# A hybrid encoder block on eight cores: readers of TensorE's results two slots later, two query weights kept, quarter loads, roots on VectorE

## The chip, the cores and the metric

The kernel runs on the 8 cores of one Trainium2 chip, all with the same program and different inputs. The metric is the device time of the slowest core in microseconds (us). A core has five engines that run in order, each its own stream: TensorE (PE, with its weight loads as PEld), VectorE (DVE), ScalarE (ACT), GpSimd (POOL) and SyncE (SP). They meet through semaphores. DMA transfers are issued by SP (plain loads) and by POOL (gathers by a list of rows).

## The reference, cut to what matters

One block with D = 1024, 1024 tokens, all float32:

```python
h = rmsnorm(x, norm1_g); proj = h @ w_in
hg = hgrn2(q, f, i, gate)          # 4 heads of 128, gated recurrence in chunks of 64, norm, silu gate
sw = window_attention(q, k, v)     # 8 heads of 64, own chunk and the one before, ALiBi, sinks
x = x + concat(hg, sw) @ w_out
# PEER: 8 heads, two halves of 128 keys each, top 16 of 16 x 16 sums, 16384 experts
q = rmsnorm(x, norm2_g) @ wq
s1, s2 = q1 @ subkeys[:, 0], q2 @ subkeys[:, 1]
idx, gates = top16(top16(s1) + top16(s2)), softmax
x = x + sum_k gelu(h . u[idx_k]) * gate_k * v[idx_k]   # 8 x 16 = 128 experts for each token
out = rmsnorm(x, final_norm_g)
```

Each core owns two chunks of 64 tokens. For the recurrence's state it also computes the blocks of tokens ahead of its chunks.

## The kernel before, in words

A core goes through eight blocks of 128 tokens, numbered 0 to 7. Blocks 0 to 3 lead up to its first chunk, 4 to 7 to its second. For each block TensorE makes the forget projection, `forgets(n)` (L1219), and the values, `values(n)` (L1232), both from the block's scaled input in `xblk`, which has two buffers. `scale_x(n)` (L385 on DVE for blocks 0, 6 and 7, L344 on POOL for the others) multiplies a loaded block by the norm's gain. A block then goes DVE `cap(n)` (L398, reads the result of `forgets(n)`), ACT `exps(n)` (L869 to L871), DVE `keys_and_forget(n)` (L410 to L414), ACT `log_forget(n)` (L877), PE `suffix(n)` (L1247, L1252), ACT `decay_suffix(n)` (L885), DVE `add_to_later(n)` (L429) and `decayed_keys(n)` (L419), PE `state_step(n)` (L1264). Per chunk and head there are level sums, decays and scores (`level_sums`, `decayed`, `level_scores`, `weights`, L1391 to L1402 on PE, L469 to L478 on DVE).

The expert part works on one chunk of 64 tokens after the other. A slot takes one expert for each of the 64 tokens and each of two heads, 128 rows of `peer_uv`; there are 64 slots for a chunk, 128 in all: POOL gathers 128 rows of 8 KB, 1 MB, into one of 7 ring buffers (L357); DVE forms the dot product (L648); ACT applies GELU, multiplies by the gate and makes a diagonal matrix (L1005, L1008, L1011); PE multiplies it with the v half and adds it up in PSUM (L1506). Gather n may start when slot n - 7 is done on PE, as the buffer is then free. A unit is 16 slots. There are eight units, 0 to 3 for the first chunk and 4 to 7 for the second; a unit's 16 rows come from `peer_queries(k)` on PE (L1469, with 2 MB of query weights), `peer_turned(k)`, `peer_scores(k)` (L1477, L1488) and a chain of 16 steps on DVE (`chosen(k, lo, hi)`, L542 to L580, whose step 14 signals `rows`); `choose(k, 15)` finishes the gates. Unit k + 1 must be chosen before gather 16 (k + 1) can start.

Slots 0 to 51 run while the second chunk's blocks 4 to 7 are computed. The order of every engine is written out by hand in one long list for each engine: a call such as `slot(28)` or `forgets(7, 0, 2)` stands where the engine is to execute it, and an engine that waits holds all that is behind it in its list.

The query weights of unit k are quarter QUARTER[k] of `peer_wq`. Two units of different chunks may use the same quarter: before, unit 4 uses what unit 3 has loaded; the other seven units each load 2 MB, and 256 KB of sub keys.

ACT has one table for exponentials and logarithms and another for GELU, and `exps_and_logs()` (L1014) switches to the first; the next GELU (L1005) switches back. The inverse roots of the norms come from an Ln and an Exp on ACT (L959, L960, L969, L970) and one Newton step on DVE (`inverse_root`, L120 to L125).

Of the kernel before, what the change touches and what calls it, by code (L numbers as in the profile page):

```python
# [6 lines left out]
P = 128  # L7
# [11 lines left out]
HG = 4  # L19
# [11 lines left out]
LN_SCALE = 2.0 ** -52  # L31
NEG = -3.0e38
# [10 lines left out]
QUARTER = [0, 1, 2, 3, 3, 0, 1, 2]  # L43
KEYS = [0, 1, 0, 1, 1, 0, 1, 0]
# [82 lines left out]

def build(nc, a):
    with ExitStack() as ctx:
# [66 lines left out]
        wq_of = [wq_a, w_gate, w_gate, w_gate, w_gate, wzi[:, 0], wzi[:, 1], w_gate]  # L196
# [18 lines left out]
        B_PART, B_SWKV, B_QT, B_KT, B_TR, B_SC, B_PT, B_OT = (4, 0), (5, 1), (6, 5), (7, 5), (7, 2), (4, 2), (7, 2), (5, 3)  # L215
# [3 lines left out]
        L = {n: sem(n) for n in ("g1_in wz0_in wz1_in wi0_in wi1_in lb_in q_in gate_in swq_in swkv_in tables_in sink_in alibi_in "  # L219
# [13 lines left out]
        def _(sp):  # L233
# [22 lines left out]
            def keys_in(unit):  # L256
                load(skT[:, KEYS[unit]], a["subkeysT"][:, 4 * QUARTER[unit]:4 * QUARTER[unit] + 4], sk_in[unit])
# [3 lines left out]
            half_in(0, "z", 0)  # L261
            half_in(0, "z", 1)
            squares_input(0)
            x_block(1)
            half_in(1, "i", 0)
            half_in(1, "i", 1)
# [50 lines left out]
            sp.wait_ge(S["q_ps"], 3)  # L317
# [57 lines left out]
        def _(dve):  # L375
# [85 lines left out]
            def decayed(g, h):  # L461
# [7 lines left out]
                v.tensor_tensor(qb[:, h], qT[:, h], dec[:, LEVELS], ALU.mult)  # L469
                v.tensor_tensor(ke, dec[:, 0:LEVELS], kT[:, h].unsqueeze(1).broadcast_to([P, LEVELS, T]), ALU.mult)  # L470
# [9 lines left out]
            def outputs(g):  # L480
# [32 lines left out]
            def inverse_norm(k, where):  # L513
# [205 lines left out]
            slots(0, 5)  # L719
            cap(4)  # L720
            chosen(1, 0, 2)
            slot(5)
            chosen(1, 2, 5)
            slot(6)
            chosen(1, 5, 8)
            slot(7)
            window_scores(1)
            slot(8)
            chosen(1, 8, 11)
            slot(9)  # L730
            chosen(1, 11, 15)
            slot(10)
            keys_and_forget(4)
            slot(11)
            window_probs(1)
            slot(12)
            cap(5)
            slot(13)
            choose(1, 15)
            slot(14)  # L740
            keys_and_forget(5)
            slots(15, 17)
            scale_x(6)
            slot(17)
            decayed_keys(4)
            decayed(1, 0)
            slot(18)
            add_to_later(5)
            slot(19)
            weights(1, 0)  # L750
            slot(20)
            chosen(2, 0, 3)
            slot(21)
            chosen(2, 3, 6)
            slot(22)
            chosen(2, 6, 9)
# [4 lines left out]
            chosen(2, 9, 12)  # L761
            slot(25)
            chosen(2, 12, 15)
            cap(6)
            slot(26)
# [1002 lines left out]
```

## Time and profile before

| what | value |
|---|---|
| median of 3 runs | 622.18 us (620.49 to 634.23) |
| profiled execution: its own time | 619.96 us |
| its span, first to last instruction, slowest core (core 4) | 618.1 us |
| spans of the eight cores | 609.2 to 618.1 us |
| PE, DVE, ACT, POOL busy | 461.0, 333.6, 229.9, 154.1 us |
| DMA moved | 178.01 MB, 134.23 MB of it gathers |

The profile's page gives the busy time of each engine, then the span in 40 equal slices of 15.45 us: a digit is the busy share of a slice in tenths, the line DMA is the mean busy share of the core's 16 DMA engines, and GB/s what they moved. Idle time of an engine that does not bound the kernel costs nothing. All rows below are of core 4. Times in them count from the span's start; the profiled execution's own time is 1.9 us longer than its span.

### The profile page before, as it was taken

How to read it: one execution, taken by the hardware profiler on the slowest of the kernel's cores; microseconds unless marked ns; L12 is line 12 of the kernel's file. 1: busy time of each engine (PE TensorE's matmuls, PEld its weight loads, DVE VectorE, ACT ScalarE, POOL GpSimd, SP SyncE). 2: the span in 40 equal slices, each digit the busy share in tenths (PEclk: the TensorE clock that was granted, in tenths of full speed). 3: DMA queues.
4: the chain of work that ended last, by engine and by line, in shares of the span. 5: the costliest groups of instructions: out<-in, count | busy, mean ns of one | idle time of the engine just before them, and what ended most of it. 6: DMA issues, size and time to landing. Idle time of an engine off the chain costs nothing.

```text
span 618.1 us, 5621 instructions; the slowest of 8 cores (609.2 to 618.1 us)
## 1 busy us (share of the span) xinstructions
PE 461.0 (75%) x1822; PEld 173.1 (28%) x1822; DVE 333.6 (54%) x785; ACT 229.9 (37%) x600; POOL 154.1 (25%) x137
## 2 busy tenths in 40 slices
PE   3999999998787998796898873755664675646563
PEld 1444644545232342232234331211120021000000
DVE  1463176438179659733776445657537536643342
ACT  0425242133225655515535542434432422332223
POOL 0100201104222422221233321252433234333310
PEclk9989999999967999897998887685696576575566
DMA  7999851036999999997789999999999999999991
GB/s 244 332 332 345 253 188 35 34 110 251 313 298 342 319 353 332 342 328 245 224 261 315 323 309 362 343 297 341 334 337 328 344 344 333 339 342 332 326 344 46
DMA packets 26668, 178.01 MB, mean 288 GB/s; under 512 B 3920, under 2 KB 4048, under 8 KB 8208
## 3 DMA queue, kind: packets, MB, share of 16 engines
q0 software_dynamic: 18432, 134.23, 64.9%
q1 hardware_dynamic: 8208, 43.44, 21.1%
q8 instruction: 14, 0.23, 0.2%
q14 instruction: 14, 0.11, 0.1%
HBM read 177.13 MB, written 0.52 MB: 287 GB/s over the span
## 4 chain that ended last, share of the span: by engine, by line
DMA 37%; PE 31%; DVE 14%; ACT 11%; issue 3%; POOL 1%; SPq 1%; DVEq 0%; POOLq 0%; ACTq 0%
DMA wq_a<-peer_uv,rows 17%; DMA pool<-peer_uv,rows 17%; PE ps L1506 8%; PE ps L1219 4%; PE ps L1232 4%; DMA lb<-hg_lb_logits 3%; DVE pool L648 3%; PE ps L1469 3%; DVE wq_a L648 2%; PE ps L1315 2%; ACT L1014 2%; ACT diag L1011 2%; ACT L1005 1%; ACT wts L1008 1%; PE ps L1247 1%
## 5 line engine op out<-in xcount | busy, mean ns | idle before, releaser
L1506 PE MATMUL ps<-pool,diag 128*64 128x512 f32 x360 | 133.9, 833 | 93.7 <-ACT diag L1011 93.5
L357 POOL DMA_INDIRECT pool<-peer_uv,rows x90 | 102.9, 1143 | 216.3 <-PE ps L1506 213.5
L1005 ACT ACTIVATE dots<-dots 128x1 f32<-128x1 f32 x128 | 25.9, 202 | 210.2 <-DVE pool L648 144.4
L648 DVE SCALAR_TENSOR_TENSOR pool<-pool,xblk 128x1024 f32<-128x1024 f32 x45 | 55.1, 1225 | 66.8 <-DMA pool<-peer_uv,rows 66.8
L1506 PE MATMUL ps<-wq_a,diag 128*64 128x512 f32 x152 | 57.2, 839 | 38.4 <-ACT diag L1011 37.9
L1219 PE MATMUL ps<-wzi,xblk 128*128 128x512 f32 x128 | 65.4, 652 | 13.4 <-DMA wzi<-w_z 10.2
L1506 PEld LDWEIGHTS ps<-pool,diag 128*64 128x64 f32 x360 | 22.3, 167 | 182.5 <-ACT diag L1011 169.2
L648 DVE SCALAR_TENSOR_TENSOR pool<-pool,h 128x1024 f32<-128x1024 f32 x45 | 54.9, 1224 | 29.7 <-DMA pool<-peer_uv,rows 29.1
L1232 PE MATMUL ps<-wzi,xblk 128*128 128x512 f32 x128 | 63.8, 636 | 0.0
L357 POOL DMA_INDIRECT wq_a<-peer_uv,rows x37 | 40.0, 1082 | 89.6 <-PE ps L1506 80.2
L1011 ACT ACTIVATE diag<-tables,wts 128x64 f32<-128x64 f32 x128 | 44.5, 348 | 4.2
L1008 ACT ACTIVATE wts<-gates,dots 128x1 f32<-128x1 f32 x128 | 37.7, 294 | 4.2
L1219 PEld LDWEIGHTS ps<-wzi,xblk 128*128 128x128 f32 x128 | 24.7, 206 | 49.0 <-issue 45.4
L648 DVE SCALAR_TENSOR_TENSOR wq_a<-wq_a,xblk 128x1024 f32<-128x1024 f32 x19 | 23.3, 1225 | 27.6 <-DMA wq_a<-peer_uv,rows 27.5
L344 POOL TENSOR_TENSOR xblk<-xblk,g1c 128x1024 f32<-128x1024 f32 x5 | 9.9, 1988 | 109.9 <-DMA xblk<-xT 109.9
L1232 PEld LDWEIGHTS ps<-wzi,xblk 128*128 128x128 f32 x128 | 24.1, 201 | 31.7 <-issue 30.6
L1506 PEld LDWEIGHTS ps<-wq_a,diag 128*64 128x64 f32 x152 | 9.8, 170 | 77.4 <-ACT diag L1011 74.0
L648 DVE SCALAR_TENSOR_TENSOR wq_a<-wq_a,h 128x1024 f32<-128x1024 f32 x19 | 23.2, 1222 | 8.9 <-DMA wq_a<-peer_uv,rows 8.7
L1005 ACT ACT_TABLE_LOAD x17 | 21.8, 1283 | 0.3
L1469 PE MATMUL ps<-pool,hT 128*64 128x256 f32 x160 | 19.4, 398 | 0.0
L398 DVE TENSOR_SCALAR ez<-ps,stat 128x512 f32<-128x512 f32 x8 | 6.0, 749 | 24.9 <-PE ps L1219 24.7
L1014 ACT ACT_TABLE_LOAD x13 | 16.7, 1283 | 0.2
(244 smaller groups left out, 547.0 us busy)
## 6 DMA issues: line engine op xcount, KB each, us to landing
pool<-w_query SPq DMA_DIRECT2D x4, 2048.0 KB, 14.8
xblk<-xT SPq DMA_DIRECT2D x8, 512.0 KB, 4.0
wout<-x SPq DMA_DIRECT2D x8, 512.0 KB, 26.1
wout<-w_out SPq DMA_DIRECT2D x1, 4096.0 KB, 18.4
wzi<-w_query SPq DMA_DIRECT2D x2, 2048.0 KB, 14.7
wzi<-w_z SPq DMA_DIRECT2D x2, 1024.0 KB, 10.2
wzi<-w_i SPq DMA_DIRECT2D x2, 1024.0 KB, 17.4
pool<-w_q SPq DMA_DIRECT2D x1, 2048.0 KB, 24.3
```

What stands on the lines that cost most here:

```text
L344: nc.gpsimd.tensor_tensor(x, x, g1c[:].unsqueeze(2).broadcast_to([P, DC, P]), ALU.mult).then_inc(S["xp"], 1)
L357: pool.indirect_dma_start(rings[s % RING], None, a["peer_uv"], bass.IndirectOffsetOnAxis(ap=at, axis=0)).then_inc(uv_in[s % RING], 16)
L648: v.scalar_tensor_tensor(u[n % RING], u[n % RING], 1.0, h2[g], ALU.mult, ALU.mult, accum_out=dots[:, n:n + 1]).then_inc(S["dot"], 1)
L1005: s.step(f(dots[:, n:n + 1], dots[:, n:n + 1], ACT.Gelu))
L1008: s.step(f(wts[:, n % DIAGS:n % DIAGS + 1], gates[:, k, at:at + 1], ACT.Copy, scale=dots[:, n:n + 1]))
L1011: f(diag[:, n % DIAGS], pair[:, 0:T], ACT.Copy, scale=wts[:, n % DIAGS:n % DIAGS + 1]).then_inc(S["diag"], 1)
L1014: nc.scalar.preload_act_table_set("natural_log_exp_and_others")
L1219: done = mm(bank(B_Z), x2[:, XBUF[n], c, :], wzi[:, 0, c, :], start=(c == 0), stop=(c == DC - 1))
L1232: done = mm(bank(B_I), x2[:, XBUF[n], c, :], wzi[:, 1, c, :], start=(c == 0), stop=(c == DC - 1))
L1315: mm(bank(B_PART[g])[0:T], own[:, c, :], w_q[:, c, :], start=(c == 0), stop=(c == DC - 1))
L1469: done = mm(bank(B_Q)[par * T:(par + 1) * T, 0:2 * P], hT[:, cc, half, :], wq_of[k][:, half * HC + cc, par * 2 * P:(par + 1) * 2 * P], sta ...
L1506: done = mm(bank(B_ACC[g])[half * T:(half + 1) * T], diag[:, n % DIAGS], vr[n % RING][:, half * HW:(half + 1) * HW], start=(m == 0), stop= ...
```

## The change

1. **Order.** PE's, DVE's and ACT's lists for slots 0 to 50 are written anew. An instruction that reads a result of PE now stands mostly one to three slots behind the matmuls that make it. Unit 2 is chosen somewhat later than before, unit 3 much later: `peer_queries(3)` stands after slot 37 on PE instead of slot 28, and the last step of unit 3's choice after slot 44 on DVE instead of slot 40.
2. **Query weights.** Units 4 and 5 use the quarters 2 and 3 that units 2 and 3 have loaded (quarter 3 goes to `wzi`, once `forgets(7)` is done with it). One load of 2 MB and one of 256 KB go.
3. **Quarter loads.** The first projections' weights come in four loads of 512 KB each instead of two of 1 MB.
4. **Roots.** Of the second chunk's norms and the first chunk's final norm, the inverse root is made on DVE alone: two integer and float operations on the bits for a start, then three Newton steps. That leaves out three of ACT's switches to the table of exponentials.
5. **First chunk.** `total_decays(0)` (8 matmul records of L1282, one Exp) goes; the same values are copied on DVE from what is already there, one column for each head.
6. **Turning.** Keys, queries and outputs are turned with `tr` (PE's transpose) instead of a product with the identity.
7. Banks and waits to suit: the window's turned probabilities use PSUM bank 3 in the second chunk.

```diff
-QUARTER = [0, 1, 2, 3, 3, 0, 1, 2]
-KEYS = [0, 1, 0, 1, 1, 0, 1, 0]
+QUARTER = [0, 1, 2, 3, 2, 3, 0, 1]
+def own_inverse_root(nc, s, r, x, tmp):
+    bits, start = tmp.bitcast(U32), r.bitcast(U32)
+    s.step(nc.vector.tensor_scalar(bits, x.bitcast(U32), 1, None, ALU.logical_shift_right))
+    s.step(nc.vector.tensor_scalar(start, bits, -1.0, ROOT_START, ALU.mult, ALU.add))
+    for _ in range(3):
+        inverse_root(nc, s, r, x, tmp)
-        wq_of = [wq_a, w_gate, w_gate, w_gate, w_gate, wzi[:, 0], wzi[:, 1], w_gate]
+        wq_of = [wq_a, w_gate, w_gate, wzi[:, 0], w_gate, wzi[:, 0], wzi[:, 1], w_gate]
+            def projection_in(k, part):
+                for n in range(DC // 2):
+                    cs = slice(2 * n, 2 * n + 2)
+                    load(wzi[:, k, cs], a["w_" + part][:, cs], L[f"w{part}{n}_in"])
-            sp.wait_ge(S["q_ps"], 3)
+            sp.wait_ge(S["z"], BLOCKS)
             queries_in(3)
-            queries_in(5)
             queries_in(6)
-            sp.wait_ge(S["s_ps"], 3)
-            keys_in(5)
...
+                if g == 0:
+                    v.tensor_copy(btot[:, h:h + 1], dec[:, LEVELS, T - 1:T])
...
-                    done = mm(bank(B_QT[g])[:, h * T:(h + 1) * T], qg[0:T, h * P:(h + 1) * P], ident[0:T, 0:T], start=True, stop=True)
+                    done = tr(bank(B_QT[g])[:, h * T:(h + 1) * T], qg[0:T, h * P:(h + 1) * P], ident[0:T, 0:T])
...
 # DVE, slots 25 to 34
-            cap(6)
             slot(26)
+            cap(6)
             weights(1, 1)
-            slot(27)
+            slots(27, 29)
+            keys_and_forget(6)
+            slot(29)
             choose(2, 15)
-            scale_x(7)
-            slot(28)
-            keys_and_forget(6)
-            slots(29, 32)
+            slots(30, 32)
             cap(7)
             slot(32)
-            chosen(3, 0, 3)
-            slot(33)
+            decayed(1, 2)
+            slots(33, 35)
             add_to_later(6)
```

The places that matter most, as each engine's order stands. DVE between slots 27 and 32 before; L648 is a slot's dot product (28, 29, then 30 and 31), L385 scales block 7, L410 to L414 are `keys_and_forget(6)`, L398 is `cap(7)`:

```order
L639 RECIPROCAL zsum<-zsum 128x1
L640 TENSOR_SCALAR gates<-gates,zsum 128x16
L385 TENSOR_TENSOR xblk<-xblk,g1c 128x512 x2
L648 SCALAR_TENSOR_TENSOR wq_a,dots<-wq_a,h 128x1024
L410 SCALAR_TENSOR_TENSOR ff<-ez,rz 128x512
L411 SCALAR_TENSOR_TENSOR kk<-ff,rz 128x512
L412 TENSOR_TENSOR kk<-kk,lb 128x512
L413 TENSOR_TENSOR ff<-ez,kk 128x512
L414 TENSOR_TENSOR ff<-ff,lb 128x512
L648 SCALAR_TENSOR_TENSOR wq_a,dots<-wq_a,h 128x1024
L648 SCALAR_TENSOR_TENSOR pool,dots<-pool,h 128x1024 x2
L398 TENSOR_SCALAR ez<-ps,stat 128x512
```

DVE between slots 25 and 29 in the change; L663 is the dot product (26, 27, 28), L390 scales block 7, L403 is `cap(6)`, L415 to L419 are `keys_and_forget(6)`:

```order
L390 TENSOR_TENSOR xblk<-xblk,g1c 128x512 x2
L663 SCALAR_TENSOR_TENSOR pool,dots<-pool,h 128x1024
L403 TENSOR_SCALAR ez<-ps,stat 128x512
L484 TENSOR_TENSOR pick<-ps,levels 64x448
L485 TENSOR_REDUCE attn<-pick 64x64
L663 SCALAR_TENSOR_TENSOR pool,dots<-pool,h 128x1024
L663 SCALAR_TENSOR_TENSOR wq_a,dots<-wq_a,h 128x1024
L415 SCALAR_TENSOR_TENSOR ff<-ez,rz 128x512
L416 SCALAR_TENSOR_TENSOR kk<-ff,rz 128x512
L417 TENSOR_TENSOR kk<-kk,lb 128x512
L418 TENSOR_TENSOR ff<-ez,kk 128x512
L419 TENSOR_TENSOR ff<-ff,lb 128x512
```

Block 7 is scaled ahead of slot 26 instead of behind slot 27 and a wait for ACT's `gates`; `cap(6)` stands one slot later than before; `cap(7)` keeps its place behind slot 31.

PE behind slot 26 before; L1506 is a slot (27 to 31), L1219 `forgets(7)` in four pieces, L1469 `peer_queries(3)`, L1477 and L1488 the rest of unit 3's scores:

```order
L1219 MATMUL ps<-wzi,xblk 128x512 x2
L1506 MATMUL ps<-pool,diag 64x512 x2
L1219 MATMUL ps<-wzi,xblk 128x512 x2
L1506 MATMUL ps<-wq_a,diag 64x512 x2
L1469 MATMUL ps<-pool,hT 64x256 x16
L1506 MATMUL ps<-wq_a,diag 64x512 x2
L1219 MATMUL ps<-wzi,xblk 128x512 x2
L1506 MATMUL ps<-pool,diag 64x512 x2
L1477 MATMUL ps<-tables,qn 128x128 x2
L1219 MATMUL ps<-wzi,xblk 128x512 x2
L1506 MATMUL ps<-pool,diag 64x512 x2
L1488 MATMUL ps<-skT,qnT 64x128 x4
```

PE behind slot 26 in the change; L1502 is a slot (27 to 31), L1387 level sums, L1219 `forgets(7)`, L1232 the first two pieces of `values(6)`:

```order
L1219 MATMUL ps<-wzi,xblk 128x512 x2
L1502 MATMUL ps<-pool,diag 64x512 x2
L1387 MATMUL ps<-levels,ffo 128x448
L1219 MATMUL ps<-wzi,xblk 128x512 x2
L1502 MATMUL ps<-wq_a,diag 64x512 x2
L1219 MATMUL ps<-wzi,xblk 128x512 x2
L1502 MATMUL ps<-wq_a,diag 64x512 x2
L1219 MATMUL ps<-wzi,xblk 128x512 x2
L1502 MATMUL ps<-pool,diag 64x512 x2
L1232 MATMUL ps<-wzi,xblk 128x512 x2
L1502 MATMUL ps<-pool,diag 64x512 x2
L1232 MATMUL ps<-wzi,xblk 128x512 x2
```

`forgets(7)` now ends behind slot 29 instead of slot 30, with nothing of unit 3 between; so between it and `cap(7)`, behind slot 31 on DVE, lie two slots instead of one.

DVE at the end of unit 3's choice, in the change; L663 is slot 44, L595 writes the rows that gather 48 needs:

```order
L567 MAX best<-rest 128x8
L570 MAX_INDEX besti<-best,rest 128x8
L574 TENSOR_TENSOR gates<-best 128x16
L581 TENSOR_SCALAR c<-besti 128x16
L582 TENSOR_SCALAR c<-besti 128x16
L584 CAST c12f<-c 128x32
L663 SCALAR_TENSOR_TENSOR pool,dots<-pool,h 128x1024
L586 TENSOR_TENSOR rest<-c12f,iota 128x512
L589 TENSOR_TENSOR rest<-rest,i12f 128x512
L592 TENSOR_REDUCE e<-rest 128x32
L594 SCALAR_TENSOR_TENSOR rowf<-e 128x16
L595 CAST rows<-rowf 128x16
```

Before, the same last step stood between slots 40 and 41; gather 48's buffer is free when slot 41 is done on PE.

## Rows read from the trace of the kernel before

**Rows 1.** The page: DMA busy tenths and GB/s of the 40 slices.

```profile
DMA  7999851036999999997789999999999999999991
GB/s 244 332 332 345 253 188 35 34 110 251 313 298 342 319 353 332 342 328 245 224 261 315 323 309 362 343 297 341 334 337 328 344 344 333 339 342 332 326 344 46
```

**Rows 2.** Stretches (from:to, length, busy us of PE, PEld, DVE, ACT, POOL; clock; DMA share; GB/s).

```profile
200.00:245.00 45.00, 43.25 (x193) 17.08 (x192) 31.93 (x75) 26.27 (x60) 15.36 (x13) 0.99 0.98 335
245.00:275.00 30.00, 24.10 (x100) 9.57 (x101) 19.13 (x38) 11.03 (x29) 7.63 (x7) 0.89 0.99 338
275.00:335.00 60.00, 47.77 (x165) 16.98 (x163) 37.23 (x86) 28.41 (x65) 15.60 (x15) 0.90 0.80 256
335.00:365.00 30.00, 24.28 (x110) 10.61 (x110) 13.68 (x32) 14.69 (x40) 9.22 (x8) 0.85 0.99 315
500.00:550.00 50.00, 30.03 (x106) 7.10 (x102) 28.04 (x70) 17.65 (x57) 18.34 (x17) 0.68 0.99 340
```

**Rows 3.** DMA issues: engine, count, KB each, us from issue to landing.

```profile
pool<-w_query SPq DMA_DIRECT2D x4, 2048.0 KB, 14.8
xblk<-xT SPq DMA_DIRECT2D x8, 512.0 KB, 4.0
wzi<-w_z SPq DMA_DIRECT2D x2, 1024.0 KB, 10.2
...
pool<-peer_uv,rows POOLq DMA_INDIRECT x90, 17.4
...
wq_a<-peer_uv,lead_row POOLq DMA_INDIRECT x1, 8.7
```

**Rows 4.** The chain that ended last, its start (start, us, what).

```profile
6.71 19.17 DMA lb<-hg_lb_logits
...
38.65 1.10 PE ps L1292 x8
...
41.16 1.79 PE ps L1282 x8
...
66.99 1.03 PE ps L1302 x8
```

**Rows 5.** PE's timeline, turns and slots (start, us, work; bracket: idle before, releaser).

```profile
275.95 1.08 PE L1506 MATMUL ps<-pool,diag 128*64 128x512 f32 x4
333.76 1.98 PE L1506 MATMUL ps<-pool,diag 128*64 128x512 f32 x4
357.80 0.66 PE L1450 MATMUL ps<-tables,rz 128*128 128x128 f32 x4
384.25 1.98 PE L1506 MATMUL ps<-wq_a,diag 128*64 128x512 f32 x4 [7.55 <-ACT diag L1011]
608.91 1.72 PE L1506 MATMUL ps<-wq_a,diag 128*64 128x512 f32 x4 [0.47 <-ACT diag L1011]
```

**Rows 6.** The stops between 256 and 296 us, timelines of PE, ACT and DVE.

```profile
259.52 3.78 PE L1219 MATMUL ps<-wzi,xblk 128*128 128x512 f32 x4 [3.26 <-DVE xblk L385]
268.12 3.62 PE L1469 MATMUL ps<-pool,hT 128*64 128x256 f32 x32
271.80 0.37 ACT L976 COPY qn<-ps 128x256 f32<-128x256 f32 x1 [10.24 <-PE ps L1469]
279.16 0.75 DVE L398 TENSOR_SCALAR ez<-ps,stat 128x512 f32<-128x512 f32 x1 [10.58 <-PE ps L1219]
287.42 1.97 PE L1506 MATMUL ps<-pool,diag 128*64 128x512 f32 x4 [5.91 <-ACT diag L1011]
293.13 0.69 DVE L429 TENSOR_TENSOR acc<-acc,ff 128x512 f32<-128x512 f32 x1 [8.57 <-PE ps L1252]
```

**Rows 7.** DVE's timeline at a choosing step and a root; ACT's group of table loads.

```profile
248.18 0.69 DVE L574 TENSOR_TENSOR rest<-rest,i12f 128x512 f32<-128x512 f32 x1
344.99 0.16 DVE L122 TENSOR_TENSOR ostat<-ostat 64x4 f32<-64x4 f32 x1 [1.74 <-ACT ostat L960]
L1005 ACT ACT_TABLE_LOAD x17 | 21.8, 1283 | 0.3
```

More of the change, by code:

```diff
@@ L1038, in _ @@
             decay_suffix(0)
-            total_decays(0)
             values(1)
@@ L1100, in _ @@
             gate_exps(1)
+            slot(11)
+            peer_queries(2)
+            slot(12)
+            keys_turned(1)
             slot(13)
-            values(4)
+            peer_turned(2)
+            slot(14)
             probs_turned(1)
-            slots(14, 16)
-            peer_queries(2)
-            slot(16)
+            slot(15)
             exps_and_logs()
@@ L1110, in _ @@
             log_forget(5)
+            slot(16)
+            peer_scores(2)
+            slot(17)
+            values(4)
             window_mixed(1)
-            slot(17)
-            peer_turned(2)
-            slots(18, 20)
-            peer_scores(2)
+            slots(18, 23)
             values(5)
-            slots(20, 23)
             exps_and_logs()
@@ L1120, in _ @@
             level_decays(1, 1)
-            slots(23, 27)
+            slots(23, 28)
             exps_and_logs()
@@ L1124, in _ @@
             gate_exps(2)
-            slots(27, 29)
-            peer_queries(3)
-            slots(29, 31)
-            peer_turned(3)
-            slot(31)
-            peer_scores(3)
+            slots(28, 32)
             exps_and_logs()
@@ L1140, in _ @@
             values(6)
-            slots(37, 41)
+            slots(37, 39)
+            peer_queries(3)
+            slot(39)
             exps_and_logs()
@@ L1144, in _ @@
             level_decays(1, 3)
-            gate_exps(3)
-            slots(41, 44)
-            values(7)
-            slot(44)
-            exps_and_logs()
-            total_decays(1)
-            slots(45, 47)
+            peer_turned(3)
+            slots(40, 42)
+            peer_scores(3)
+            slot(42)
+            values(7)
+            slots(43, 45)
+            exps_and_logs()
+            total_decays()
+            gate_exps(3)
+            slots(45, 48)
             output_squares(1)
-            slot(47)
-            exps_and_logs()
-            output_root(1)
             slots(48, 51)
             x_squares(1)
-            slot(51)
-            exps_and_logs()
-            x_root(1)
-            slot(52)
+            slots(51, 53)
             peer_queries(4)
@@ L1291, in keys_turned @@
                 for h in range(HG):
[L1292 removed]
+                    done = tr(bank(B_KT[g])[:, h * T:(h + 1) * T], kk[OWN, h * P:(h + 1) * P], ident[OWN, OWN])
                 done.then_inc(S["KT"], 1)
@@ L1519, in _ @@
             suffix(0)
-            total_decays(0)
             values(1, HC, DC)
@@ L1576, in _ @@
             forgets(4, 6, DC)
-            slot(4)
-            queries_turned(1)
-            window_turned(1)
-            slot(5)
+            slots(4, 6)
+            window_scores(1)
             forgets(5, 0, 2)
             slot(6)
-            window_scores(1)
             forgets(5, 2, 4)
```

272 lines of the change are left out of this document (131 added, 141 removed).

## The prediction

> **What bounds the kernel now.** I read the 40 slices first. Up to slice 6 the DMA engines are busy, in slices 6 to 8 they rest, and from slice 9 (139 us) on they are nearly full to the end, at some 340 GB/s, with one hole at slices 18 to 20 (245, 224 and 261 GB/s) [rows 1]. The second view is the table of stretches: at 500 to 550 us the DMA share is 0.99 at 340 GB/s while PE is busy 30.03 of 50 us; at 200 to 275 us the share is 0.98 and 0.99; at 275 to 335 us it is only 0.80 [rows 2]. So the gathers bound the kernel from 139 us on: 1.048 MB a slot by 340 GB/s is 3.08 us, and from slot 56 (384.25 us) to slot 127 (608.91 us) 71 slots take 224.7 us, 3.16 each [rows 5]. What pays in that part is less traffic, or a filled hole. The hole is (1 - 0.80) x 60 = 12.0 us of DMA time.
>
> The third view is the timelines at the hole. PE waits 3.26 us for block 7's scaling, then does `peer_queries(3)` for 3.62 us; ACT stands 10.24 us at the reader of those queries, DVE 10.58 us at `cap(7)`, the reader of `forgets(7)`; then PE waits 5.91 us for ACT, and DVE 8.57 us at `add_to_later(6)`, which may write only when `suffix(6)` has read [rows 6]. While an engine waits for PE, the next dot products and diagonals stand behind it in its list, no ring buffer comes free, and POOL can issue no gather.
>
> The fourth is the chain's start. The load of the logits ends at 25.88 us, and from 38.65 us the chain runs through PE [rows 4]. The first gathers are issued after that chain, so what is cut from it starts the gathers sooner.
>
> **The change part by part**, against the profiled execution's own 619.96 us. That is 0.36% under the median of the runs shown.
>
> *Start.* `total_decays(0)` takes 1.79 us of the chain and goes. Three groups of four turnings as products (1.10 us for keys, 1.03 us for queries, outputs alike) become transposes [rows 4]; four of those of 128 columns take 0.66 us [rows 5], so I take 0.4 us off each, 1.2 in all (bounds 0 and 2.0). The four small copies on DVE that replace the decays cost at most 0.16 us each [rows 7], mostly beside PE; I put 0.2 us. Sum: 1.8 + 1.2 - 0.2 = 2.8 us sooner. The Trainium skill ("TensorE: Matmul & The Clock Gate", Terms) has the transpose mode four times faster for float32, which would make 2.4 us of the 1.2; the trace's 0.66 us for four, though each has twice the columns, does not show so much.
>
> *Quarters.* PE may begin on the first 512 KB, but the chain's start is the logits' load, behind the same number of bytes. I take 0; PE's earlier start could give up to 1.9 us (two chunks of matmuls fewer behind the last load; two took 3.78 us at the low clock [rows 6], half of that at the full one), extra issue work on SP could cost 1.
>
> *Query weights.* 2 MB and 256 KB go, 2.36 MB by 340 GB/s [rows 2, 3]: 6.9 us. Before, the loads for units 5 and 6 went out together at 331 us, into a stretch with a share of 0.99 [rows 2], so this is time that bounds. If PE set the pace in that stretch, it would be half.
>
> *The hole.* Four edits bear on it. Block 7 is scaled ahead of slot 26, so the 3.26 us wait of PE goes; `peer_queries(3)` leaves this place, and with it ACT's 10.24 us; `forgets(7)` ends one slot earlier, which takes DVE's 10.58 us; `decayed(1, 2)` and slots 33 and 34 stand ahead of `add_to_later(6)`, which takes the 8.57 us [rows 6]. ACT's block between slots 31 and 32 stays, so most of the 5.91 us wait of PE stays too, with some slow clock behind it. Late next is PE itself. From slot 30 (275.95) to slot 44 (333.76) is 57.8 us [rows 5]. There PE is busy 47.77 of 60 us [rows 2], so 46.0, and `peer_queries(3)` with its turning and scores moves in: 3.62 [rows 6] and some 1.1, in all 50.7. DMA needs 14 x 3.08 = 43.1 us there and the load of unit 3's weights, which moves in too, 6.9: 50.0. So 7.1 us can be saved in this piece and up to 6.9 in the one before, which the load leaves, but no more than the hole's 12.0. I take 7, about half of the 14, as PE would otherwise have to run without a gap; bounds 0 and 12.
>
> *Unit 3's late choice.* The new wait. Gather 48 may start when slot 41 is done on PE, but its rows now come when DVE has done slot 44 and the last steps of the choice. If the gathers bound, then as DVE takes up slot 44 the gathers 45 to 47 are under way, 9.2 us of work. DVE needs 1.2 us for the dot, some 2.4 for three steps of 0.69 [rows 7] and two short ones, POOL 1.1 to issue; an unhindered gather lands in 8.7 us [rows 3], 3.1 of them data, so 5.6 of lead. 1.2 + 2.4 + 1.1 + 5.6 - 9.2 = 1.1 us of empty DMA. I take 1.1; the worst is below.
>
> *Nothing.* ACT loses three pairs of table loads of 1.28 us [rows 7], 7.7 us. One pair stood at slot 68, where the DMA engines are full anyway. DVE gets 14 operations of some 0.2 us with gaps for the outputs' root, 2.8 us, where it spent 1.74 us waiting for ACT and 0.8 on four operations [rows 7]. The seven gathers in flight, landing a median of 17.4 us after issue [rows 3], cover both. If that cover were gone, each root would cost 0.3 us more or less. The readers of units 1 and 2 and of blocks 4 to 6 move where the share was already 0.98 and more.
>
> Sum: 619.96 - 2.8 - 0 - 6.9 - 7 + 1.1 = 604.3. The profiled execution is 2.2 us under the median of its runs, and the new one may stand so too: I say **605**.
>
> **The rivals.**
>
> *The whole hole fills* and the late choice hides behind the load for unit 6: 619.96 - 2.8 - 6.9 - 12 = 598. For: two independent stops go. Against: PE at 50.7 us needs every gap. Chance 0.09.
>
> *PE sets the pace.* From 200 to 365 us it is busy 43.25 + 24.10 + 47.77 + 24.28 = 139.4 of 165 us [rows 2]. If its waits only move, the hole gives nothing net and the load saved gives half: 619.96 - 2.8 - 3.5 = 614. For: at 200 to 245 us PE is busy 43.25 of 45. Against: there the DMA share was 0.98 all the same. Chance 0.18.
>
> *The readers' places do not do what they should*: as many waits as before, with other names, while the loads do go: 619.96 - 2.8 - 6.9 = 610. For: PE still waits for ACT's block before slot 32, and `level_sums(1, 3)` stands right behind the slot whose `weights(1, 2)` it needs. Chance 0.13.
>
> *Slower: the ring runs dry at gather 48.* The case decides if DVE comes to slot 44 with 45, 46 and 47 already landed, that is if PE has held the ring back. Then the DMA engines have nothing for the 9.2 us of the three gathers, and the 10.3 us above until the first bytes of gather 48: up to 19.4 us. With the hole not gained, as PE then sets the pace: 604.3 - 1.1 + 7 + 19.4 = 630, slower than before. For: rows for gather 48 came before slot 41 till now, and unit 3's weights are loaded late. Against: three gathers in flight are nearly enough, and the weights for unit 6 go out at just that time. Chance 0.07, 0.03 of it over 2%.
>
> *The small loads cost at the start.* A block of 512 KB lands in 4.0 us [rows 3], where 340 GB/s would give 1.5: 2.5 us fixed. Four more loads with nothing beside them would put the logits 10 us later: 615. Against: 1 MB in the queue landed in 10.2 us [rows 3] with full engines around it. The Trainium skill ("DMA: Bandwidth & Descriptors", Measured) asks for DMAs of at least 1 MiB for 75% of the peak, which speaks against this edit; no row here shows such a loss in a filled queue. Chance 0.03.
>
> **How the numbers follow.** My forecast has 0.50, with a range of its own from 599 to 611. About 2% is what a measurement of this kernel can tell from no change; 2% under 622.18 is 609.7. Faster by more: 0.09, nine tenths of 0.50 and 0.06 of the 0.13 at the edge, 0.60. Slower by more: 0.03, and 0.01 for what I have not seen: 0.04. The rest 0.36. The range goes from 595 (the whole hole, and PE's 1.9 us from the quarters, and 1 for a quick run) to 617 (PE's pace, and the small loads); the slower case and the tails are left out.
>
> **What would show it.** Right: `total_decays(0)` gone and the first gather some 3 us sooner; MB moved 175.6 instead of 178.0; no DVE wait over 5 us at `cap(7)` or `add_to_later(6)`; the DMA share from 275 to 335 us at 0.9 or more. Unit 3: POOL waits for `rows` before gather 48, and the DMA share behind it dips by about 1 us. Wrong: a new wait of DVE or ACT of 5 us or more between slots 10 and 50; PE busy over 0.95 of its time there with DMA below 0.9; a POOL wait for `rows` over 10 us; the logits landing later than 27 us.

## The result, and the profile after

The changed kernel's profiled execution takes **604.56 us**, forecast 605. The median of its four runs is 616.29 us (604.56 to 619.25), but in three of them the cores of one die ran at a lower clock, and every ratio given here leaves such runs out, while medians and ranges keep them. From 604.56 and a fifth time of 605.03 the change takes 0.9734 of the time of the kernel before, with a 95% interval of 0.9674 to 0.9793, so it is faster by 2.1 to 3.3%. Timed again in the experiments on another chip it has 603.44 us (601.18 to 605.77), ratio 0.9692 [0.9652, 0.9732].

The page of the changed kernel, DMA busy tenths and GB/s in 40 slices of 15.07 us, to be held against [rows 1], and its bytes:

```profile
span 602.7 us, 5569 instructions; the slowest of 8 cores (593.2 to 602.7 us)
...
DMA  7999871117999999999996999999999999999991
GB/s 229 312 319 322 277 279 35 36 41 250 310 338 301 333 341 331 342 339 333 341 321 209 319 339 302 347 360 314 340 337 340 340 332 341 337 339 335 332 334 32
DMA packets 26956, 175.65 MB, mean 291 GB/s; under 512 B 3952, under 2 KB 4080, under 8 KB 9136
```

Before, three slices were low (245, 224 and 261 GB/s). Now slices 18 and 19 are full, and one deep dip stands at slice 21 (209 GB/s, 316 to 331 us). The old hole is closed (it began with slice 18, at 278 us), and a narrower one has opened at 316 us. The table of stretches (from:to, length, busy us of PE, PEld, DVE, ACT, POOL; clock; DMA share; GB/s), against [rows 2]:

```profile
200.00:245.00 45.00, 42.62 (x153) 15.03 (x154) 33.05 (x79) 22.25 (x59) 14.62 (x12) 0.92 0.99 337
245.00:275.00 30.00, 27.35 (x93) 9.33 (x93) 21.09 (x38) 17.85 (x40) 11.16 (x9) 1.00 1.00 338
275.00:305.00 30.00, 27.04 (x116) 11.49 (x115) 17.30 (x30) 14.77 (x34) 9.16 (x8) 0.94 1.00 336
305.00:335.00 30.00, 22.77 (x110) 10.45 (x106) 20.73 (x60) 11.09 (x36) 10.14 (x8) 0.89 0.80 264
275.00:335.00 60.00, 49.81 (x222) 21.94 (x220) 38.03 (x90) 25.86 (x70) 19.30 (x16) 0.91 0.90 300
335.00:365.00 30.00, 21.73 (x136) 9.42 (x136) 21.29 (x72) 9.62 (x32) 10.38 (x9) 0.88 0.99 332
```

At 275 to 305 us no DMA time is empty, at 305 to 335 us (1 - 0.80) x 30 = 6.0 us. As a mean of the eight cores, 275 to 335 us had 13.3 us of empty DMA time before and has 5.0 now. That stretch in the timelines of POOL, DVE and PE (start, us, work; bracket: idle before, and what ended it):

```profile
305.82 0.94 POOL L362 DMA_INDIRECT pool<-peer_uv,rows  x1 [2.20 <-PE ps L1502]
322.24 1.67 POOL L362 DMA_INDIRECT pool<-peer_uv,rows  x1 [15.49 <-PE ps L1502]
324.22 1.80 POOL L362 DMA_INDIRECT wq_a<-peer_uv,rows  x1 [0.31 <-issue]
326.32 1.99 POOL L362 DMA_INDIRECT wq_a<-peer_uv,rows  x1 [0.30 <-issue]
```

```profile
307.62 0.49 DVE L557 MAX8 v<-ss 128x8 f32<-128x128 f32 x2 [3.20 <-ACT ss L999]
...
310.50 1.22 DVE L663 SCALAR_TENSOR_TENSOR wq_a<-wq_a,h 128x1024 f32<-128x1024 f32 x1
...
315.31 1.22 DVE L663 SCALAR_TENSOR_TENSOR wq_a<-wq_a,h 128x1024 f32<-128x1024 f32 x1
...
318.27 1.23 DVE L663 SCALAR_TENSOR_TENSOR pool<-pool,h 128x1024 f32<-128x1024 f32 x1
...
321.80 0.17 DVE L595 CAST rows<-rowf 128x16 uint32<-128x16 f32 x1
321.88 1.22 DVE L663 SCALAR_TENSOR_TENSOR pool<-pool,h 128x1024 f32<-128x1024 f32 x1
```

```profile
306.45 0.59 PE L1502 MATMUL ps<-pool,diag 128*64 128x512 f32 x1
...
306.63 1.02 PE L1502 MATMUL ps<-pool,diag 128*64 128x512 f32 x3
...
312.72 1.35 PE L1502 MATMUL ps<-wq_a,diag 128*64 128x512 f32 x4 [3.16 <-ACT diag L1021]
```

POOL issues gather 47 at 305.82 and then nothing for 15.49 us. PE had done slot 41, whose buffer gather 48 needs, before 308 us (306.45 and 306.63), so the buffer is not the reason, though the bracket names PE. The rows of unit 3 are written at 321.80, and gather 48 leaves at 322.24; after it a row of gathers goes out with gaps of 0.3 us, since their buffers had come free meanwhile. On the other seven cores, and on seven of eight in the repeat below, the same row has `<-DVE rows` in its bracket; the wait is 15.2 to 15.6 us on all of them. DVE waits 3.20 us for the copy of unit 3's scores; between 307.62 and the rows it has one unbroken queue: the whole of unit 3's choice, `weights(1, 3)`, and the dots of slots 42, 43 and 44 (310.50, 315.31, 318.27). The stretch between, by engine, and the DMA view of 300 to 330 us in 40 slices of 0.75 us:

```profile
307.60:322.00 14.40, 9.66 (x25) 3.93 (x24) 13.62 (x44) 3.16 (x11) 0.00 (x0) 0.76 0.62 209
```

```profile
DMA  9899998989999989899863100000098996999999
GB/s 350 306 350 328 306 317 295 382 306 404 339 339 371 284 339 360 328 350 339 284 273 142 55 22 11 0 0 0 0 350 350 350 306 284 459 415 360 251 273 229
```

DVE is busy 13.62 of 14.40 us, POOL not at all. The transfers run out from about 315 us on and are at nothing from 319 to 322 us; the seven buffers' reserve was used up. It is not gather 48 that ends the hole: the engines move 350 GB/s again from 321.75 us, before gather 48 is issued at 322.24. What they move is the 2 MB of unit 6's query weights, which SP issues once `values(7)` is done:

```profile
319.53 0.33 SPq L244 DMA_DIRECT2D wzi<-w_query  x1
```

The start, from the chain of waits, against [rows 4], and the first gathers on POOL (core 6 of after; before's were issued at 141.48 and 146.98):

```profile
9.19 18.57 DMA lb<-hg_lb_logits
48.87 16.80 DMA xblk<-xT
```

```profile
140.62 1.11 POOL L362 DMA_INDIRECT wq_a<-peer_uv,lead_row  x1 [20.59 <-DVE lead_row L604]
146.12 0.94 POOL L362 DMA_INDIRECT wq_a<-peer_uv,rows  x1 [4.39 <-DVE rows L595]
```

The logits are issued at 9.19 instead of 6.71 and land at 27.76 instead of 25.88. The gathers start 0.9 us sooner on the slowest core of each kernel (6 now, 4 before), not 2.8, and as a mean of the eight cores no sooner at all (140.06 against 139.94).

On these two cores the time from the first gather to the end of the span shrinks from 476.6 to 462.1 us, 14.5 us. The parts: 2.36 MB less, 6.9; empty DMA at 275 to 335 us 12.0 before and 6.0 now, 6.0; shares of 0.99 and 1.00 for 0.98 and 0.99 at 200 to 275 us, 0.8. That is 13.7; with the 0.9 at the start it leaves 0.8 of the spans' 15.4 us without a place. By the means of the eight cores (spans 614.0 and 598.2 us) it is 6.9 for the bytes and 8.3 for the empty time, 15.2 of 15.8.

### The profile page after: what moved, and what is told of

Same layout as the page of the kernel before. It is cut to its first block, busy times and chain, and to the rows that moved or that the text cites. A ratio compares the mean times of both kernels' runs of the same rounds, so it can differ in the third digit from the quotient of the medians.

```text
span 602.7 us, 5569 instructions; the slowest of 8 cores (593.2 to 602.7 us)
## 1 busy us (share of the span) xinstructions
PE 458.4 (76%) x1790; PEld 168.8 (28%) x1790; DVE 339.3 (56%) x815; ACT 220.6 (37%) x587; POOL 152.9 (25%) x137
## 2 busy tenths in 40 slices
DMA packets 26956, 175.65 MB, mean 291 GB/s; under 512 B 3952, under 2 KB 4080, under 8 KB 9136
## 4 chain that ended last, share of the span: by engine, by line
DMA 40%; PE 29%; DVE 14%; ACT 10%; issue 3%; SPq 1%; POOL 0%; DVEq 0%; POOLq 0%; ACTq 0%
DMA pool<-peer_uv,rows 22%; DMA wq_a<-peer_uv,rows 12%; PE ps L1502 8%; PE ps L1219 4%; PE ps L1232 4%; DMA lb<-hg_lb_logits 3%; DVE pool L663 3%; DMA xblk<-xT 3%; PE ps L1465 3%; PE ps L1437 2%; DVE wq_a L663 2%; ACT diag L1021 1%; ACT wts L1018 1%; SPq L244 1%; ACT L1015 1%
## 5 line engine op out<-in xcount | busy, mean ns | idle before, releaser
L1502 PE MATMUL ps<-pool,diag 128*64 128x512 f32 x360 | 136.6, 843 | 75.5 <-ACT diag L1021 75.4
L362 POOL DMA_INDIRECT pool<-peer_uv,rows x90 | 98.9, 1099 | 199.7 <-PE ps L1502 195.4
L663 DVE SCALAR_TENSOR_TENSOR pool<-pool,xblk 128x1024 f32<-128x1024 f32 x45 | 55.2, 1227 | 66.5 <-DMA pool<-peer_uv,rows 66.4
L1502 PE MATMUL ps<-wq_a,diag 128*64 128x512 f32 x152 | 55.8, 822 | 43.1 <-ACT diag L1021 43.1
L1219 PE MATMUL ps<-wzi,xblk 128*128 128x512 f32 x128 | 64.8, 647 | 10.4 <-DMA wzi<-w_z 10.3
L663 DVE SCALAR_TENSOR_TENSOR pool<-pool,h 128x1024 f32<-128x1024 f32 x45 | 54.6, 1222 | 30.3 <-DMA pool<-peer_uv,rows 29.9
L1502 PEld LDWEIGHTS ps<-pool,diag 128*64 128x64 f32 x360 | 23.2, 169 | 165.9 <-ACT diag L1021 156.5
L362 POOL DMA_INDIRECT wq_a<-peer_uv,rows x37 | 43.1, 1166 | 91.7 <-PE ps L1502 74.7
L1232 PE MATMUL ps<-wzi,xblk 128*128 128x512 f32 x128 | 64.2, 639 | 0.0
L663 DVE SCALAR_TENSOR_TENSOR wq_a<-wq_a,xblk 128x1024 f32<-128x1024 f32 x19 | 23.3, 1225 | 26.0 <-DMA wq_a<-peer_uv,rows 25.9
L1219 PEld LDWEIGHTS ps<-wzi,xblk 128*128 128x128 f32 x128 | 24.7, 205 | 44.7 <-issue 44.3
L1232 PEld LDWEIGHTS ps<-wzi,xblk 128*128 128x128 f32 x128 | 24.1, 202 | 33.8 <-issue 33.2
L1502 PEld LDWEIGHTS ps<-wq_a,diag 128*64 128x64 f32 x152 | 9.2, 165 | 84.2 <-ACT diag L1021 80.7
L663 DVE SCALAR_TENSOR_TENSOR wq_a<-wq_a,h 128x1024 f32<-128x1024 f32 x19 | 23.2, 1223 | 8.5 <-DMA wq_a<-peer_uv,rows 8.3
L1465 PE MATMUL ps<-pool,hT 128*64 128x256 f32 x128 | 15.6, 398 | 0.0
L1311 PE MATMUL ps<-pool,xblk 128*64 128x512 f32 x32 | 14.8, 598 | 0.0
L1312 PE MATMUL ps<-pool,xblk 128*64 128x512 f32 x32 | 14.8, 598 | 0.0
## 6 DMA issues: line engine op xcount, KB each, us to landing
wzi<-w_z SPq DMA_DIRECT2D x4, 512.0 KB, 10.2
wzi<-w_i SPq DMA_DIRECT2D x4, 512.0 KB, 15.2
```

The source lines that it names most:

```text
L362: pool.indirect_dma_start(rings[s % RING], None, a["peer_uv"], bass.IndirectOffsetOnAxis(ap=at, axis=0)).then_inc(uv_in[s % RING], 16)
L663: v.scalar_tensor_tensor(u[n % RING], u[n % RING], 1.0, h2[g], ALU.mult, ALU.mult, accum_out=dots[:, n:n + 1]).then_inc(S["dot"], 1)
L1219: done = mm(bank(B_Z), x2[:, XBUF[n], c, :], wzi[:, 0, c, :], start=(c == 0), stop=(c == DC - 1))
L1232: done = mm(bank(B_I), x2[:, XBUF[n], c, :], wzi[:, 1, c, :], start=(c == 0), stop=(c == DC - 1))
L1311: mm(bank(B_PART[g])[0:T], own[:, c, :], w_q[:, c, :], start=(c == 0), stop=(c == DC - 1))
L1312: done = mm(bank(B_PART[g])[OWN], own[:, c, :], w_gate[:, c, :], start=(c == 0), stop=(c == DC - 1))
```

## The experiments

My theory after the result: the readers' new places and the early scaling fill the old hole, the load saved counts in full, and the late choice of unit 3 opens the new hole, since DVE comes to slot 44 with gathers 45 to 47 landed. Rivals: the dip is PE's or the ring's doing and would stand there with early rows too; the loads gave nothing, or it was unit 3's load, moved to 267 us, that filled the old hole; the quarters cost time at the start; the roots took or gave some.

The first four share a chip and runs of the kernel before (623.32 us).

**The changed kernel again**, as the base.

> The changed kernel again, so that the others have it beside them on the same chip. Fast runs at 604 to 606 us, ratio 0.973 to 0.979 to the kernel before. In its profile the empty DMA time around gather 48 is 5 to 6 us again, and POOL waits about 15 us for the rows of unit 3.

603.44 us, 0.9692 [0.9652, 0.9732]. POOL stands again, 5 us later in time:

```profile
327.72 1.67 POOL L362 DMA_INDIRECT pool<-peer_uv,rows  x1 [15.59 <-DVE rows L595]
```

**Halves instead of quarters.**

```diff
-                for n in range(DC // 2):
-                    cs = slice(2 * n, 2 * n + 2)
+                for n in range(2):
+                    cs = slice(n * HC, (n + 1) * HC)
```

> Undoes one part: the first projections' weights come in two loads of 1 MB again, all else as changed. Theory (four more issues on SP put the logits' load later, 27.76 us instead of 25.88 us, and the gathers' start moves with it): logits land at 25.9 to 26.3 us, first gather 1 to 2 us sooner, total 603. Rival (the chain at 50 to 66 us runs over the load of block 2's input, which the logits do not set): logits sooner, first gather the same within 0.4 us, total the same, 605.

603.22 us, 0.9689 [0.9651, 0.9727]: no difference, as the rival had it. As a mean of the eight cores DVE first uses the logits at 25.24 us instead of 27.10, and the lead gather (the first, ahead of slot 0's rows) is issued at 139.60 instead of 140.76. So the quarters cost 1.9 us at the logits; the 1 us at the gathers is within what two executions differ by (below), and the end does not show it within some 3 us either way. The Trainium skill ("DMA: Bandwidth & Descriptors", Measured) asks for DMAs of 1 MiB and more; the 512 KB loads did make the logits later here, but by 1.9 us and not by the 10 of my rival.

**Unit 5's weights and sub keys loaded once more.**

```diff
+            sp.wait_ge(S["q_ps"], 4)
+            queries_in(5)
             queries_in(6)
+            sp.wait_ge(S["s_ps"], 4)
+            keys_in(5)
```

> Doubles one suspected cost: the changed kernel loads quarter 3 of the query weights and its sub keys once more for unit 5 (2.36 MB, after unit 3 has used them). Theory (DMA bytes bound from 139 us on): 6.9 us more, 611 to 612. Rival (PE sets the pace up to slot 51 and hides half of it, or the load falls into the hole before gather 48): 0 to 3.5 us more, 605 to 608.

611.6 us (610.67 to 629.12), 0.9825 [0.978, 0.987]: 8.2 us more than the base by the medians, 8.3 by the ratios with 3.7 either way, where 6.9 is the bytes' own time. The load takes its full time. It does not deepen the hole by an amount that shows: as a mean of the eight cores 5.9 us are empty at 275 to 335 us, and 5.8 in the base.

**Unit 3 two slots earlier.** On PE `peer_queries(3)` moves from behind slot 37 to ahead of slot 36, its turning and scores follow by slots 36 and 37; ACT's readers with them; and on DVE the choice begins two slots earlier and its last step comes ahead of slot 44 instead of behind it (calls that stand one below the other are joined here):

```diff
 DVE
-slots(39, 41), decayed_keys(7), decayed(1, 3)
-slot(41), chosen(3, 0, 4), slot(42), weights(1, 3), chosen(3, 4, 7)
-slot(43), chosen(3, 7, 11), slot(44), chosen(3, 11, 15), slot(45)
+slot(39), chosen(3, 0, 3), slot(40), decayed_keys(7), decayed(1, 3)
+slot(41), chosen(3, 3, 7), slot(42), weights(1, 3), chosen(3, 7, 10)
+slot(43), chosen(3, 10, 15), slots(44, 46)
```

> Changes one thing in the changed kernel's order: unit 3's queries stand behind slot 35 on PE instead of slot 37, their turning and scores behind suffix(7) and slot 37, the readers on ACT and the choice on DVE follow, the last step of the choice behind slot 43 instead of slot 44. Theory (the late choice leaves the DMA engines empty for 5 to 6 us before gather 48): the hole shrinks to 0 to 3 us, total 600 to 602. Rival (the hole comes from PE and ACT being behind, whatever unit 3 does): hole and total stay, 604 to 606. Other rival: a wait for the weights of unit 3 or for DVE's new place takes back what is gained.

597.63 us (596.03 to 599.92), 0.9599 [0.9565, 0.9632]: **5.8 us under the base**, and below the 600 to 602 that I expected. The GB/s of the 40 slices, the stretch, and POOL at gather 48:

```profile
GB/s 228 345 328 349 240 262 35 36 1 230 305 313 329 335 337 342 338 338 329 334 336 333 336 343 350 344 291 337 325 338 339 338 342 338 330 338 339 332 332 35
```

```profile
275.00:335.00 60.00, 49.12 (x228) 19.80 (x228) 42.27 (x107) 27.39 (x74) 19.30 (x17) 0.97 0.98 334
```

```profile
314.36 1.67 POOL L362 DMA_INDIRECT pool<-peer_uv,rows  x1 [9.27 <-DVE rows L595]
```

The dip is gone. POOL still waits 9.27 us for the rows (9.6 to 9.8 on the other cores), and it costs nothing: gathers in flight bridge it. So a wait of 9.3 us is covered and one of 15.5 costs 6.0 us of empty DMA. In both kernels SP issues the 2 MB for unit 6 some 2.6 us ahead of gather 48 (311.84 and 314.36 us here), so neither figure is that of the ring of buffers alone.

The next four share another chip and runs of the kernel before (621.15 us).

**The change without its saved load.**

```diff
-QUARTER = [0, 1, 2, 3, 2, 3, 0, 1]
+QUARTER = [0, 1, 2, 3, 3, 0, 1, 2]
-            sp.wait_ge(S["z"], BLOCKS)
+            sp.wait_ge(S["q_ps"], 3)
             queries_in(3)
...
+            queries_in(5)
             queries_in(6)
```

> The changed kernel's order with the loads of the kernel before: quarter 3 loaded to the gate's place as soon as unit 2's queries are done and kept for unit 4, units 5 and 6 loaded after block 7's values. It tells the order's gain from the load's. Theory (the load saved is worth the 8.2 us that loading it again cost): 611 to 613, with the hole before gather 48 partly filled by the loads for units 5 and 6. Rival (the order brings nearly everything, 15 us and more): 604 to 607.

614.15 us (612.99 to 616.04), 0.9891 [0.9862, 0.9919], above the 611 to 613 that I expected. All the rest of the change is worth 7.0 us, and the loads then 9.4 by the run with the roots on ACT beside it (604.74), more than the 6.9 of their bytes. Its stretches:

```profile
275.00:305.00 30.00, 24.75 (x99) 10.39 (x100) 17.58 (x29) 12.00 (x29) 7.07 (x6) 0.83 1.00 325
305.00:335.00 30.00, 24.95 (x94) 10.34 (x88) 21.64 (x62) 15.19 (x39) 8.11 (x7) 0.77 0.66 233
275.00:335.00 60.00, 49.71 (x189) 20.73 (x188) 39.22 (x91) 27.19 (x68) 15.18 (x13) 0.80 0.83 279
```

The old hole's place is full (1.00) although unit 3's weights are loaded early again, so it was the order that closed it and not the load moved into it. The new hole is larger: 10.2 us of empty DMA on this core, and 7.9 as a mean of the eight cores, against 5.0 and 5.8 in the two executions of the change and 6.6 with the roots on ACT. That can account for the 2.5 us that the loads are worth beyond their bytes; why the hole grows was not looked into further.

**Gathers 48 to 63 without the wait for unit 3's rows.**

```diff
-                elif s % TOPK == 0:
+                elif s % TOPK == 0 and s != 3 * TOPK:
-rows[:, s // TOPK, ...]
+rows[:, 2 if s // TOPK == 3 else s // TOPK, ...]
```

> Takes away one wait: gathers 48 to 63 use the rows of unit 2, so POOL waits for no choice of unit 3 (these 16 slots fetch other experts than they should; the work is the same). Theory (the wait for unit 3's rows empties the DMA engines): hole 0 to 1.5 us, 4 to 6 us faster than the changed kernel, 598 to 600. Rival (DVE, held by the choice, is what delays slots 42 to 44 and so the buffers): 603 to 605.

In this kernel the 16 slots of unit 3 fetch unit 2's experts again, so its output is not that of the reference; the number of gathers and their bytes are the same. 597.49 us (596.38 to 598.27), 0.9621 [0.9596, 0.9647]: 7.2 us under the run with the roots on ACT beside it, 4.4 under the base by the ratios, where I expected 4 to 6. Taking this one wait away gives what the earlier choice gives:

```profile
275.00:335.00 60.00, 50.43 (x221) 22.21 (x221) 40.91 (x95) 28.95 (x78) 18.37 (x17) 0.91 0.98 333
```

The clock (0.91) and PE's busy time are those of the changed kernel, and the DMA share goes from 0.90 to 0.98. That speaks against PE as the cause of the dip. A gain from fetching the same rows twice does not show: the engines move 333 GB/s here and 334 with unit 3 early.

**The roots back on ACT**, with their switches of table.

```diff
-                if g == 0:
-                    dve.wait_ge(S["ors"], 1)
-                    inverse_root(...)
-                else:
-                    own_inverse_root(...)
+                dve.wait_ge(S["ors"], g + 1)
+                inverse_root(...)
```

> Undoes one part: the roots of the second chunk's norms and of the first final norm are made on ACT again, with its three switches of table. Theory (they lie beside the gathers): the same within 1 us, 603 to 605. Rival (each switch delays a slot that the ring can't hide just behind the hole at gather 48): 606 to 609.

604.74 us (601.63 to 619.04), 0.9734 [0.9701, 0.9767]: equal to the change's 0.9734 of the first timing, above the base's 0.9692 with intervals that overlap. An effect of the roots is not resolved; the difference of the medians is 1.3 us across two chips, and by the ratios 2.6 with some 3 either way.

**One edit alone, in the kernel before: block 7 scaled ahead of slot 26.**

```diff
 DVE
-choose(2, 15), scale_x(7)
+choose(2, 15)
-chosen(2, 12, 15), cap(6), slot(26)
+chosen(2, 12, 15), scale_x(7), cap(6), slot(26)
```

> The kernel before with one move: DVE scales block 7 ahead of cap(6) and slot 26 instead of behind slot 27 and the wait for unit 2's gates. Theory (the hole of 12 us comes from the whole chain of readers that stand too near, this is one link): PE's wait of 3.3 us ahead of forgets(7) goes, the hole shrinks by 2 to 4 us, 617 to 620. Rival (this link starts the whole hole): 610 to 613. Other rival (no use, the next wait takes it): 621 to 623.

617.15 us (615.07 to 617.91), 0.9931 [0.9906, 0.9956]: 4.0 us from moving one operation, as expected. The share at 275 to 335 us is 0.85 on the slowest core, where it was 0.80:

```profile
275.00:335.00 60.00, 47.22 (x173) 18.34 (x175) 39.19 (x93) 30.37 (x70) 18.21 (x15) 0.89 0.85 278
```

As a mean of the eight cores 8.7 us are empty instead of 13.3, which is 4.6 us and fits the total. The rest of the old hole needs the readers' new places or the absence of `peer_queries(3)`, which I did not separate.

The last four share that chip and later runs of the kernel before (620.8 us). Three build on the better version, and three look at the start.

**Unit 3 early, again.**

> The version with unit 3 earlier once more, beside the next two on the same chip: ratio 0.957 to 0.963 to the kernel before, 596 to 598 us.

597.37 us, 0.9603 [0.9565, 0.964]. It repeats.

**The same, with block 2's input loaded ahead of the last four inputs of the squares.**

```diff
+            sp.wait_ge(S["i"], 2)
+            x_block(2)
             for k in range(4, BLOCKS):
                 squares_input(k)
-            sp.wait_ge(S["i"], 2)
-            x_block(2)
```

> The version with unit 3 earlier, and block 2's input is put on SP's queue ahead of the inputs of the last four squares (2 MB). Theory (block 2's input, scaled at 61 to 67 us and landing behind those 2 MB, holds PE's first chunk, and the start's cuts are lost in that wait): block 2 scaled 3 to 6 us sooner, first gather 1.5 to 3 us sooner, total 594 to 596. Rival (the squares' inputs, now later, hold ACT or the output weights as long): the same or 1 us slower.

597.45 us, 0.962 [0.9589, 0.965]; I had expected 594 to 596. Block 2 is scaled at 57.65 us instead of 63.66 (mean of the cores), the lead gather leaves at 139.98 instead of 140.45, and the total is the same. The longest DMA pieces of the chain at the start, 48.87 to 65.67 us for this input, were not what held the first gather.

**That and halves.**

> As the one before, with the first weights in two loads of 1 MB each again. Theory (with block 2's wait gone the logits' load sets the start, so the 1.9 us of the quarter loads show): 1 to 2 us faster than with quarters, 593 to 595. Rival (no effect, as without block 2's move): the same within 0.5 us.

597.73 us (595.21 to 603.57), 0.9626 [0.9577, 0.9675]. The lead gather leaves at 137.93, 2 us sooner than in the version before; the gain of 1 to 2 us that I expected of the total is not there, but as the interval is 3 us wide on each side it is not excluded either.

**The changed kernel with the old start**: `total_decays(0)` and its Exp, and products with the identity instead of transposes; DVE's four copies of the decays go.

```diff
+            total_decays(0)
...
-done = tr(bank(B_KT[g])..., ident[OWN, OWN])
+done = mm(bank(B_KT[g])..., ident[OWN, OWN], start=True, stop=True)
```

> The changed kernel with the start's edits undone: total_decays(0) on PE and ACT, and keys, queries and outputs turned by a product with the identity. Theory (the cuts of PE's time at the start are lost in the wait for block 2's input, all but those behind it): 0 to 1.2 us slower than the changed kernel, 603 to 605. Rival (my sum for the start): 2.8 us or more slower, 606 to 608.

606.59 us (606.04 to 610.28), 0.9773 [0.9737, 0.9809], above the 603 to 605 that I expected and where the rival had it. The change had 0.9734 and 0.9692 beside other runs, so this is 2.4 to 5.0 us slower; its interval overlaps with the first one's and just misses the second's. The lead gather is issued at 143.56 as a mean of the cores. The means of all runs, one execution each: the lead gather, and the time that the DMA engines stand empty at 275 to 335 us:

```
                         lead gather, us    empty DMA, us
before                   139.94             13.3
before, block 7 early    141.09              8.7
change, twice            140.06, 140.76      5.0, 5.8
halves                   139.60              5.3
reload                   139.73              5.9
old loads                140.10              7.9
roots on ACT             141.05              6.6
old start                143.56              5.8
no rows wait             140.01              0.8
unit 3 early, twice      141.47, 140.45      0.7, 0.5
block 2 first            139.98              0.5
block 2 first, halves    137.93              0.8
```

Kernels that share a start differ by 1.7 us, which is how well one execution tells it. The old start is outside that: about 3 us, as forecast. Yet the change as a whole starts its gathers no sooner than the kernel before (140.06 and 140.76 against 139.94 and 141.09). Up to the lead gather, the kernel before and the one with the old start differ by the quarters alone, so here it is the quarters that take the 3 us back. They can be followed half way: POOL scales block 2 at 62.2 and 62.3 us (mean of the cores) in the two kernels before, at 62.5 with halves, and at 63.9, 64.1 and 64.4 with quarters (old start, change, change again). That is 1.8 us; the rest is within what one execution tells.

## Why the prediction was right, and where it was not

The total and the range held, and the likeliest case came true in its main line: the gathers bound the kernel, less traffic and a filled hole pay. Two terms were off by 5 us each, in opposite directions, and the start by 2 to 3, so the match of 604.56 with 605 is partly luck.

- **Start, forecast 2.8.** The working of the edits themselves held (four turnings in 0.69 us instead of 1.10 for the keys, in 0.46 for the queries, so 1.6 and 2.4 times as fast; about 3 us at the lead gather by the run with the old start). The failed step is "I take 0" for the quarters: the logits stand behind the same bytes, but SP issues them at 9.19 instead of 6.71, and they land 1.9 us later. I had put the extra issue work at 1 us as the worst. In all the gathers started 0.9 us sooner from slowest core to slowest core, and not measurably in the mean.
- **Query weights, forecast 6.9.** The reload cost 8.2 with 3.7 either way, the other comparison gave 9.4. The bytes are right (178.01 to 175.65 MB), and 6.9 lies within the first figure. The second goes with a larger hole before gather 48 (7.9 us against 5.0 to 6.6); that it is the reason was not shown.
- **The hole, forecast 7.** It was filled wholly, 12.0 us: from 275 to 305 us the share is 1.00, and no reader stood there for 10 us as before [rows 6]. The longest DVE waits in that place, and ACT's wait for `peer_queries(3)`:

```profile
293.99 0.69 DVE L434 TENSOR_TENSOR acc<-acc,ff 128x512 f32<-128x512 f32 x1 [4.38 <-PE ps L1252]
...
301.51 0.69 DVE L424 TENSOR_TENSOR kd<-kd,st 128x512 f32<-128x512 f32 x1 [3.37 <-ACT kd L895]
```

```profile
298.39 0.37 ACT L986 COPY qn<-ps 128x256 f32<-128x256 f32 x1 [7.84 <-PE ps L1465]
```

  The step that failed is "I take 7, about half of the 14, as PE would otherwise have to run without a gap". PE was busy 27.04 of 30 us there, about as much as I had reckoned (50.7 of 57.8), and the DMA engines were full all the same. With unit 3 early 0.5 to 0.7 us of the 13.3 stay empty, so the order fills all but that.
- **Unit 3's late choice, forecast 1.1.** It cost 6.0 us of empty DMA, 5.8 in the total when the choice came earlier. The mechanism, its place and its sign in the trace were as written; the size failed at one assumption, that gathers 45 to 47 are still under way when DVE takes up slot 44. I counted DVE's time from slot 44 on (one dot and the choice's last steps). But gather 47, the last that unit 2's rows allow, left at 305.82, before the choice had begun at 307.62, and DVE then needed 14.2 us for all of the choice, three dots and `weights(1, 3)`. So the slower rival's condition came true: at 318.27 us, when DVE takes up slot 44, the transfers are at 11 GB/s. Its price of 19.4 us did not. The 9.2 us in it are wrongly added, since gathers that have landed before slot 44 leave no empty time behind it; the 10.3 us to the first bytes of gather 48 are what its condition gives, and unit 6's weights, which the rival named in its "against", cut them short. Nor did the old hole stay, as it assumed.
- **Roots, forecast 0.** Nothing resolved either way: 1.3 us between the medians.
- **Quick signs.** MB, the share of 0.90 and the absence of long DVE waits at `cap(7)` and `add_to_later(6)` said right. Two other signs of being right did not come: the first gather was not 3 us sooner, and the dip was 6 us and not 1. Three of my signs of error did come: POOL waited 15.49 us for the rows (limit 10), the logits landed at 27.76 us (limit 27), and ACT waited 7.84 us for `peer_queries(3)` (limit 5).

By measured terms, from slowest core to slowest core: 619.96 - 0.9 (start) - 6.9 (bytes) - 12.0 (the hole) + 6.0 (the new hole) - 0.8 (shares before it) = 605.4, beside 604.56.

## What to carry to other kernels

When a ring of buffers feeds the bound and the feeder also needs a computed list, count from the last feed that the old list allows to the moment the new list is written, with everything that stands in the list's engine between, not from the last step alone: here, with seven buffers and a 2 MB load issued just ahead, 9.3 us were covered and 15.5 us cost 6. Moving that list's matmuls two slots and its last step one slot forward gave 1% and **a version that beats both kernels, 597.4 to 597.6 us, ratio 0.960**. And a filled hole is best checked one slice further on, since the profile's dip may only have moved.

## What was not expected of the hardware

With the DMA engines at a share of 1.00, PE at 27.04 of 30 us busy did not hold the gathers back; with seven gathers in flight, a busy share of 0.9 on PE was no bound here. Splitting 1 MB loads into 512 KB ones cost on the issuing side: the issues for `w_z` take SP 1.87 us instead of 0.91, those for `w_i` end at 8.46 us instead of 5.95, and the logits wait behind them. Before and in the change:

```profile
1.65 0.91 SPq L235 DMA_DIRECT2D wzi<-w_z  x2
...
3.65 2.30 SPq L235 DMA_DIRECT2D wzi<-w_i  x2
5.99 1.27 SPq L235 DMA_DIRECT2D lb<-hg_lb_logits  x2
```

```profile
1.65 1.87 SPq L244 DMA_DIRECT2D wzi<-w_z  x4
...
5.45 3.01 SPq L244 DMA_DIRECT2D wzi<-w_i  x4
8.50 1.48 SPq L244 DMA_DIRECT2D lb<-hg_lb_logits  x2
```

And a first gather 2 us sooner (block 2 first, with halves) did not move the end measurably, while one 3 us later (the old start, which also has the second chunk's products back) made the total 2.4 to 5.0 us longer. A kernel bound by its gathers from there on should show both; with intervals of 3 us the first stays open.
